# The down projections of a decoder layer by seven products of block pairs, with weight sums written over the weights

### What does this kernel compute?

```
h = x + 1/2 * rmsnorm((silu(n @ Wg) * (n @ Wu)) @ Wd) * g,   n = rmsnorm(x)        # first FFN
h = h + rmsnorm(mixer(rmsnorm(h) @ W_in) @ W_out) * g
h = h + 1/2 * rmsnorm((silu(n @ Wg') * (n @ Wu')) @ Wd') * g                        # second FFN
y = h + rmsnorm(sigmoid(h @ W_pg) * (p @ W_pp)) * g                                 # embedding
```

### What does the change do?

D1 and D2 take the rows in pairs of blocks. With A the hidden rows (upper index the block of the pair, lower the half of the 22 feature tiles) and B the halves of Wd (feature half, column half), a pair costs seven products of 11 matmuls in place of eight: A11 B11 (first), A12 B21 (second), S1 T1 (fifth), S2 T2 (sixth), S3 T3 (seventh), A22 T4 (fourth), S4 B22 (third). In the order of the program the first products of all four pairs come first, then the second, fifth and sixth of all pairs, then seventh, fourth and third pair by pair. The sums S1 to S4 and T1 to T4 are made by VectorE, S1 in `nT`, the others over `hmid`; T1 in free room of the ring, T2, T3 and T4 over the weights. The odd block of the first pass is still 44 matmuls. The rows of a pair are finished in the order 1, 0, 3, 2, 5, 4, 7, 6 (first pass: 8 before them), as is the order of the transposed copies. The same output is computed up to rounding.

The fills of Wd are laid out by quarters; fill 3 is issued before the end of the gate/up products, fill 4 takes the slot of the last gate/up weights. T1 needs fills 0, 1, 3 and 4, T2 also 5. VectorE's and ScalarE's programs have their steps for the pairs written out one by one: y1, y2, y3 are ScalarE's copies of a bank after the first, sixth and seventh product, c11, c12, c22 the additions of VectorE that complete a quarter of the result, sq its squares with the sum over the row, mean and rstd the small steps of the root, z the product of a quarter with the gain, h_even and h_odd the row updates.

```
+MAIN = {"11": 0, "21": 2, "12": 3, "22": 5}
+REST = {"11": (1, 0), "21": (1, 3), "12": (4, 0), "22": (4, 3)}
+DOWN_REST = (1, 4)
+HK = NFF // 2
+Q = range(4)
+CYB = (6, 7, 0, 1)
+CXB = (4, 5, 2, 3)
...
+        self.done = ([8] if self.odd else []) + [1, 0, 3, 2, 5, 4, 7, 6]
+        self.second = (1, 2, 3, 0) if self.odd else (0, 1, 2, 3)
+        self.fifth = (2, 3, 0, 1) if self.odd else (0, 1, 2, 3)
...
+            def product(i, q, bank, lhs, name, start):
+                for k in range(HK):
+                    ins = pe.matmul(bank_ap(bank), lhs(k), quarter(p, ffn, name, k, k + 1),
+                                    start=(start and k == 0), stop=(k == HK - 1), skip_group_check=True)
+                ins.then_inc(*pe_dn.up(p, st, i, q))
+            def first(q):
+                bank = start_on(CYB[q], dve_dn.done(p, st, "z21", q))
+                product(1, q, bank, lambda k: hm_pairs[:, k, q, 0, :], "11", True)
...
+            def sixth(q):
+                pe.wait_ge(*act_dn.done(p, st, "y1", q))
+                product(6, q, CYB[q], lambda k: hm_pairs[:, k, q, 0, :], "11", False)
+            def seventh(q):
+                pe.wait_ge(*act_dn.done(p, st, "y2", q))
+                product(7, q, CYB[q], lambda k: hm_pairs[:, k, q, 1, :], "12", False)
+            def fourth(q):
+                pe.wait_ge(*act_dn.done(p, st, "y3", q))
+                product(4, q, CYB[q], lambda k: hm_pairs[:, HK + k, q, 1, :], "21", False)
+            def third(q):
+                pe.wait_ge(*dve_dn.done(p, st, "c22", q))
+                product(3, q, CXB[q], lambda k: hm_pairs[:, HK + k, q, 0, :], "22", False)
...
+            landed(f0)
+            landed(f0 + 1)
+            pe.wait_ge(*dve_st.done(p, ffn, HK // 2, P.nsub - 1, "h12", 0))
+            for q in Q:
+                first(q)
+            landed(f0 + 2)
+            pe.wait_ge(*dve_st.done(p, ffn, LAST_PAIR, P.nsub - 1, "h12", 0))
+            if P.odd:
+                odd_half(0)
+            for q in P.second:
+                second(q)
+            if P.odd:
+                for i in (3, 4, 5):
+                    landed(f0 + i)
+                odd_half(1)
+            pe.wait_ge(*dve_dn.done(p, st, "s1", 1))
+            pe.wait_ge(*dve_dn.done(p, st, "t1"))
+            for q in P.fifth:
+                fifth(q)
+            pe.wait_ge(*dve_dn.done(p, st, "s2", 1))
+            pe.wait_ge(*dve_dn.done(p, st, "t2"))
+            for q in Q:
+                sixth(q)
+            pe.wait_ge(*dve_dn.done(p, st, "s3"))
+            pe.wait_ge(*dve_dn.done(p, st, "t3"))
+            seventh(0)
+            seventh(1)
+            pe.wait_ge(*dve_dn.done(p, st, "t4"))
+            fourth(0)
+            landed(f0 + 4)
+            landed(f0 + 5)
+            pe.wait_ge(*dve_dn.done(p, st, "s4"))
+            third(0)
+            seventh(2)
+            fourth(1)
+            third(1)
+            seventh(3)
+            fourth(2)
+            third(2)
+            fourth(3)
+            third(3)
+            ring["n"] = 4
...
+            def copy(q, i, name, bank, room):
+                act.wait_ge(*pe_dn.done(p, st, i, q))
+                act.activation(out=room, in_=bank, func=AF.Copy).then_inc(*act_dn.up(p, st, name, q))
...
+            def rstd(b, key):
+                s = stat_post[p, st, b]
+                act.wait_ge(*act_dn.done(p, st, "mean", b))
+                act.wait_ge(*act_dn.done(p, st, *key))
+                act.activation(out=s[:, 2:3], in_=s[:, 1:2], func=AF.Ln, bias=s[:, 0:1],
+                               scale=4.0 / D).then_inc(*act_dn.up(p, st, "ln", b))
+                act.wait_ge(*act_dn.done(p, st, "ln", b))
+                act.activation(out=s[:, 3:4], in_=s[:, 2:3], func=AF.Exp,
+                               scale=-0.5).then_inc(*act_dn.up(p, st, "rstd", b))
+            def sq11(q):
+                act.wait_ge(*dve_dn.done(p, st, "c11", q))
+                act.wait_ge(*pe_dn.done(p, st, 6, q))
+                act.wait_ge(*dve_dn.done(p, st, "s4"))
+                square(2 * q, 0, ("sq11", q), c11_room(q).rearrange("p (k s) -> p k s", k=4), down_junk(q))
+                mean(2 * q, ("sq11", q))
+            def sq22(q):
+                act.wait_ge(*dve_dn.done(p, st, "c22", q))
+                square(2 * q + 1, 0, ("sq22", q), nt_room(2 * q + 1),
+                       down_junk(q).rearrange("p j (two s) -> p j two s", two=2))
+                mean(2 * q + 1, ("sq22", q))
+            def sq21(q):
+                act.wait_ge(*pe_dn.done(p, st, 4, q))
+                square(2 * q + 1, 1, ("sq21", q), bank_ap(CYB[q]).rearrange("p (k s) -> p k s", k=4), down_junk(q))
+                rstd(2 * q + 1, ("sq21", q))
+            def sq12(q):
+                act.wait_ge(*dve_dn.done(p, st, "c12", q))
+                square(2 * q, 1, ("sq12", q), nt_room(2 * q),
+                       down_junk(q).rearrange("p j (two s) -> p j two s", two=2))
+                rstd(2 * q, ("sq12", q))
...
+            for q in Q:
+                y1(q)
+            if P.odd:
+                odd(0)
+                mean(P.odd, ("sqo", 0))
+                odd(1)
+                rstd(P.odd, ("sqo", 1))
+                squared(P.odd)
+            for q in Q:
+                y2(q)
+                sq11(q)
+            y3(0)
+            y3(1)
+            sq22(0)
+            sq21(0)
+            sq12(0)
+            squared(1)
+            y3(2)
+            squared(0)
+            sq22(1)
+            sq21(1)
+            sq12(1)
+            squared(3)
+            y3(3)
+            squared(2)
+            sq22(2)
+            sq21(2)
+            sq12(2)
+            sq22(3)
+            squared(5)
+            sq21(3)
+            squared(4)
+            sq12(3)
+            squared(7)
+            squared(6)
...
+            def s1():
+                dve.wait_ge(*dve_st.done(p, ffn, LAST_PAIR, P.nsub - 1, "h12", 0))
+                dve.wait_ge(*pe_st.done(p, ffn, LAST_PAIR, P.nsub - 1, 3, 1))
+                for i in range(2):
+                    tt(nT_pairs[:, 0:6 - i, :, i, :], A21[:, i::2], A22[:, i::2], ALU.add).then_inc(*dve_dn.up(p, st, "s1", i))
+            def s3():
+                dve.wait_ge(*dve_dn.done(p, st, "s1", 1))
+                tt(A21, A11, A21, ALU.subtract).then_inc(*dve_dn.up(p, st, "s3"))
+            def s2():
+                dve.wait_ge(*dve_dn.done(p, st, "s3"))
+                dve.wait_ge(*pe_dn.done(p, st, 1, 3))
+                for i in range(2):
+                    tt(A11[:, i::2], nT_pairs[:, 0:6 - i, :, i, :], A11[:, i::2],
+                       ALU.subtract).then_inc(*dve_dn.up(p, st, "s2", i))
+            def s4():
+                dve.wait_ge(*dve_dn.done(p, st, "s2", 1))
+                dve.wait_ge(*pe_dn.done(p, st, 2, P.second[-1]))
+                tt(A12, A12, A11, ALU.subtract).then_inc(*dve_dn.up(p, st, "s4"))
+            def t1():
+                fills_in(0, 1, 3, 4)
+                for k0, k1 in ((0, 8), (8, 10), (10, 11)):
+                    ins = tt(quarter(p, ffn, "t1", k0, k1), quarter(p, ffn, "12", k0, k1),
+                             quarter(p, ffn, "11", k0, k1), ALU.subtract)
+                ins.then_inc(*dve_dn.up(p, st, "t1"))
...
+            def c22(q):
+                dve.wait_ge(*act_dn.done(p, st, "y3", q))
+                dve.wait_ge(*pe_dn.done(p, st, 5, q))
+                room = nt_room(2 * q + 1)
+                tt(room, k8(bank_ap(CXB[q])), room, ALU.add).then_inc(*dve_dn.up(p, st, "c22", q))
+            def c12(q):
+                dve.wait_ge(*act_dn.done(p, st, "y2", q))
+                dve.wait_ge(*pe_dn.done(p, st, 3, q))
+                room = nt_room(2 * q)
+                tt(room, k8(bank_ap(CXB[q])), room, ALU.add).then_inc(*dve_dn.up(p, st, "c12", q))
...
+            def z21(q):
+                dve.wait_ge(*act_dn.done(p, st, "sq21", q))
+                if q:
+                    dve.wait_ge(*dve_post.done("h", p, st, 2 * q - 1))
+                tt(sg_t[:, 0, :], bank_ap(CYB[q]), gain(g)[:, 0:512]).then_inc(*dve_dn.up(p, st, "z21", q))
...
+            def h_even(q):
+                b = 2 * q
+                dve.wait_ge(*dve_dn.done(p, st, "z11", q))
+                dve.wait_ge(*dve_dn.done(p, st, "z12", q))
+                row_in(b)
+                rstd = stat_post[p, st, b][:, 3:4]
+                stt(h_t[:, b, 0:512], c11_room(q), rstd, h_t[:, b, 0:512], ALU.mult, ALU.add)
+                hi = k8(h_t[:, b, 512:1024])
+                stt(hi, nt_room(b), rstd, hi, ALU.mult, ALU.add).then_inc(*dve_post.up("h", p, st, b))
...
+            if P.odd:
+                zo(0)
+                s2()
+                c11(1)
+                c11(2)
+                t2()
+                c11(3)
+                c11(0)
+                s4()
+                t4()
+                zo(1)
+                dve.wait_ge(*dve_dn.done(p, st, "zo", 1))
+                h_from_sg(P.odd)
+                t3()
```

(66 more changed lines are left out.)

279 lines of the change are left out of this document (203 added, 76 removed).

### Where does the old version spend its time?

One profiled execution on the slowest core, in us unless ns is written; L12 is line 12 of the kernel. 1 busy time (PEld: TensorE's weight loads), 2 busy tenths in 40 slices (PEclk: granted clock), 3 DMA queues, 4 the chain that ended last, 5 costly groups with the idle time before them and its releaser, 6 DMA issues.

```text
span 1267.3 us, 21870 instructions; the slowest of 8 cores (1262.1 to 1267.3 us)
## 1 busy us (share of the span) xinstructions
PE 1227.1 (97%) x6873; PEld 665.3 (52%) x6952; DVE 769.6 (61%) x1186; ACT 556.1 (44%) x1215; POOL 94.2 (7%) x185
## 2 busy tenths in 40 slices
PE   8999999999999999999999999999999889999996
PEld 6567774455545677754444444444444334444443
DVE  3367761557688677734357667615567957771447
ACT  3335541444457355522168254414444724441237
POOL 2000010001000000010010000100010000001000
PEclk9999999999999999999999999999999999999999
DMA  9498449219824445468179975592496254548613
GB/s 210 95 219 185 71 72 146 50 26 178 137 46 79 89 76 88 73 104 143 31 155 266 230 114 82 86 149 48 86 166 117 53 98 68 95 76 138 116 25 133
DMA packets 88495, 140.08 MB, mean 111 GB/s; under 512 B 58304, under 2 KB 58560, under 8 KB 87872
## 3 DMA queue, kind: packets, MB, share of 16 engines
q0 software_dynamic: 25296, 90.25, 45.1%
q1 hardware_dynamic: 63088, 48.43, 14.7%
HBM read 206.03 MB, written 9.51 MB: 170 GB/s over the span
## 4 chain that ended last, share of the span: by engine, by line
PE 85%; DVE 6%; ACT 3%; issue 3%; DMA 2%; DVEq 0%; SPq 0%; ACTq 0%
PE ps L439 34%; PE ps L508 18%; PE ps L528 9%; PE ps L544 8%; PE ps L411 5%; PE ps L416 5%; PE ps L497 3%; PE ps L575 1%; DMA nT<-nbr 1%; PE ps L628 1%; DMA h<-xT 1%; DVE nT L1023 1%; DVE big L1026 1%; DVE nbr L1023 1%; DVE big L1023 1%
## 5 line engine op out<-in xcount | busy, mean ns | idle before, releaser
L439 PE MATMUL ps<-nT,ring 128*128 128x288 bf16 (+1 forms) x1622 | 269.5, 318 | 11.4 <-DVE big L1026 6.8
L439 PEld LDWEIGHTS ps<-nT,ring 128*128 128x128 bf16 x1632 | 159.2, 98 | 106.0 <-issue 17.3
L439 PE MATMUL ps<-ring 128*128 128x288 bf16 (+1 forms) x1215 | 205.6, 318 | 0.5
L508 PE MATMUL ps<-ring,big 128*128 128x512 bf16 x776 | 170.8, 379 | 0.8
L1463 POOL DMA_DIRECT2D ring<-w x170 | 89.9, 537 | 1074.4 <-PE ps L439 418.6
L1026 DVE TENSOR_TENSOR zsc<-ps,gains 128x1024 f32<-128x1024 f32 x51 | 62.2, 1220 | 171.3 <-ACT big L789 171.1
L439 PEld LDWEIGHTS ps<-ring 128*128 128x128 bf16 x1224 | 120.5, 98 | 69.1
L1026 DVE TENSOR_TENSOR zsc<-ps,zsc 128x288 f32<-128x288 f32 (+2 forms) x208 | 110.4, 545 | 50.6 <-PE ps L439 26.8
L789 ACT ACTIVATE big<-ps 128x1024 bf16<-128x1024 f32 x51 | 51.7, 1014 | 203.6 <-PE ps L528 104.5
L748 ACT ACTIVATE zsc<-ps 128x288 f32<-128x288 f32 (+1 forms) x204 | 95.7, 472 | 80.5 <-PE ps L439 61.7
L508 PEld LDWEIGHTS ps<-ring,big 128*128 128x128 bf16 x792 | 77.5, 98 | 93.4
(11 more groups left out here) (121 smaller groups left out, 1130.5 us busy)
## 6 DMA issues: line engine op xcount, KB each, us to landing
ring<-w POOLq DMA_DIRECT2D x170, 512.0 KB, 11.6
h<-x SPq DMA_DIRECT2D x17, 512.0 KB, 17.6
gains<-gain SPq DMA_DIRECT2D x12, 512.0 KB, 7.7
y<-big SPq DMA_DIRECT2D x12, 512.0 KB, 10.6
big<-xT SPq DMA_DIRECT2D x2, 2048.0 KB, 16.4
h<-xT SPq DMA_DIRECT2D x2, 1536.0 KB, 13.7
y<-zsc SPq DMA_DIRECT2D x4, 512.0 KB, 8.4
h<-xT SPq DMA_DIRECT2D x2, 768.0 KB, 6.7
```

The lines of the kernel that those rows point to most:

```text
L439: ins = pe.matmul(out, weight[:, m, 128 * k:128 * k + 128], tokens[:, k0 + k, :], start=(start and k == 0), stop=(k == 3), skip_group_chec ...
L508: ins = pe.matmul(out, lhs(k), slot(f0 + k // 4)[:, o:o + 512], start=(k == 0), stop=(k == nk - 1))
```

### How fast was the old version?

| | |
|---|---|
| median of 3 runs | 1268.32 us (1268.04 to 1268.81) |
| span of the profiled execution, slowest core | 1267.3 us (cores 1262.1 to 1267.3) |
| TensorE busy | 1227.1 us, 97% |
| VectorE, ScalarE busy | 769.6 us (61%), 556.1 us (44%) |
| chain that ended last | PE 85%, DVE 6%, ACT 3% |

### What happened to the run time?

The kernel now needs 1.0% more time.

The changed kernel takes 1.0104 times the kernel before (95% interval 1.0086 to 1.0122), 1281.5 us on 1268.3: slower by 13. The forecast was 1281. In many executions of the changed kernel, and in all of those of c0_changed, e5_banks, e6_all and e7_pairs, the cores of at least one die (a half of the chip, cores 0 to 3 or 4 to 7) ran at a lower granted clock, so for these four the spans of cores 0 to 3 are compared, from the executions in which these cores kept the higher clock, and the rows of after are those of its core 0.

What follows compares the result with a forecast made beforehand. TensorE, busy 97% of the 1267.3 us span, was taken as the bound. Terms 10.7 + 9.8 - 3.1 - 8.0 + 3.4 = +12.8 gave 1280.1; the runs' median stands 1.0 above the span, so 1281 us, range 1262 to 1293.

Steps and rivals of the forecast that it cites:

- Matmuls removed: In the four down stages: 44 matmuls fewer each, 9.5 us a stage, together 176 and 38.0 us.
- Sums cost nothing: Down stages: VectorE's eight sums, 3.1 us each, are covered by the first two products, so TensorE does not wait.
- Pace of a pair: First FFN's down: VectorE and ScalarE, chained by two round trips, need 14.1 us a pair; TensorE offers one every 7.1.
- First FFN, pass 1: First FFN's down to the mixer's first value tile, pass 1: TensorE waits exceed the cut, +10.7 us before clock loss.
- First FFN, pass 0: Same stretch in pass 0: the chain starts 9.5 us later and ends in ScalarE, +9.8 us before clock loss.
- Second FFN, pass 0: Down stage 9.5 us shorter, but the next pass's first x tile loads late and delays ScalarE: net -3.1 us.
- Last stage: Second FFN's down of pass 1 to the end: 9.5 us cut, about 1.5 lost at ScalarE's sigmoids, -8.0 us.
- Clock: TensorE slows to the 1.2 GHz level after long waits before the mixer's tiles; 1.7 us counts once a pass, +3.4.
- The rival "row work keeps pace": First FFN's down: ScalarE's steps run beside VectorE's, 9.2 us a pair, total 1242 us; decides below some 12; chance 0.18.

Runs made afterwards that it cites:

- c0_changed: The changed kernel itself, unedited, run again beside others on one chip: span 1278.0 us on cores 0 to 3, against 1265.1 for the kernel before.
- e5_banks: Changed kernel with pass 0's PSUM bank rotation advanced four banks ahead of the second FFN's gate/up: span 1282.9 us against 1278.0, cores 0 to 3.
- e6_all: Changed kernel with reordered row steps in the first FFN's down, earlier x tile load and the bank jump of e5_banks: span 1243.5 us, cores 0 to 3.
- e7_pairs: e6_all with TensorE's last products of the first FFN's down ordered by pairs, row steps to match: span 1237.8 us, cores 0 to 3.
- e3: Changed kernel with the weight sum T1 made twice in each down stage: 1285.2 us, ratio 1.0133 to the kernel before.
- e4: Changed kernel with most squares of the first FFN's down taken over 128 columns: 1262.1 us, ratio 0.9951 to the kernel before.
- e1: Changed kernel with ScalarE's and VectorE's steps of the first FFN's down in another order: 1249.7 us, ratio 0.9853 to the kernel before.
- e9: Changed kernel with reordered row steps, earlier x tile load, and pass 0's mixer starting on bank 0 instead of 4: 1240.3 us, ratio 0.9779.

### Why was the prediction right, and where not?

The time, the sign and the main cause were as forecast. By its steps:

- **Matmuls removed, 38.0 us.** 176 weight loads fewer, 66.5 us for 308 products where nothing waits. Right.
- **Sums cost nothing.** One sum of 5632 elements took 3.09 us (3.1 forecast), T1 ended 13.9 us after the stage's start (14.9 forecast; needed at 19.0). TensorE waits for none, and e3 shows the room left.
- **Pace of a pair, 14.1 us.** 13.7 and 14.0 us. e4 and e1 show the cause, the round trips.
- **First FFN, pass 1, +10.7 and clock 1.7.** +12.8 measured. The wait in the down was forecast at 3.6 and 2.5 more; it was 3.88 and 33 matmuls that took 3.1 us over 7.1; the second of the two waits did not show, its place was under these slow matmuls. Counted from the stage's start the first tile began at 79.4 (78.4 forecast), the second at 100.7 (100.6). The row names a step of ScalarE (L1068) for the end of the second wait, but TensorE's program does not wait for that step there: it waits for the copies of the c banks (L1062, over at 923.9) and for the transposed copy of block 6. This went out right behind the norm, which ended at 923.3, and landed 3.0 us later, at 926.4, 0.4 ahead of TensorE's start at 926.8. So the hand-over was the one forecast:

```profile
923.44 1.23 SPq L1989 DMA_TRANSPOSE nT<-nbr  x1
```

- **First FFN, pass 0, +9.8 and 1.7.** +10.5. TensorE's restart behind ScalarE's copies of the c banks (L1062, as forecast) came 104.2 us after the stage's start instead of 105.8.
- **Second FFN, pass 0, -3.1.** -4.1. The load went out 9.7 us late (9 forecast), landed after 8.1 (9.4), the squares waited 6.3 (7), and TensorE waited 2.6 us at the statistic on core 0 where 5 was reckoned. The term was mis-sized by 1.0.
- **Last stage, -8.0.** -7.8.
- **Clock, +3.4.** The level of 1.2 GHz shows behind each of the four long waits: a granted 0.53 and 0.55 of full speed in the first 3 us behind the waits of pass 0, 0.50 and 0.52 behind those of pass 1 (windows below). The second tile's stretch of pass 1 took 15.4 us for 63 matmuls that take 13.6 at 0.216 each: 1.8 lost, where 1.7 was reckoned. The price was taken from a row of one core (core 4); on the other seven cores of that execution the matmuls behind the same wait of 2.45 us ran at the full rate (below). That the drop came at each of the new waits was thus not in the row; it hung on their being longer, as the prediction said.
- **What failed:** the prediction held every stretch between the stages for unchanged. The two stretches with the second FFN's gate/up came out +3.4 and -2.9 us. In pass 0 it is the reset of the bank counter, which took the wait at the seven products from 2.45 to 4.53 us (e9, which undoes it, gives some 3 us back); for pass 1 the same cause is argued, not shown. The two nearly cancel, which is luck; neither was looked for.
- **The rival "row work keeps pace"** (1242, decided below 12 us a pair) did not come about with this change's order. With e1's it did, at 1249.7; e4's 11.2 us a pair gave 1262.1, faster than before, as the deciding point had it.

Clock windows of after, core 0 (the last figures: granted clock, DMA share, GB/s), behind the four waits and behind that inside the down of pass 1:

```profile
271.50:274.50 3.00, 3.00 (x11) 1.42 (x12) 1.02 (x2) 2.56 (x9) 0.00 (x0) 0.53 0.00 0
...
288.70:291.70 3.00, 2.99 (x11) 1.46 (x12) 2.90 (x7) 2.50 (x6) 0.00 (x0) 0.55 0.29 56
...
889.50:892.50 3.00, 2.97 (x8) 1.05 (x9) 1.18 (x2) 2.24 (x6) 0.00 (x0) 0.50 0.25 47
...
905.50:908.50 3.00, 2.78 (x7) 1.05 (x9) 1.02 (x2) 2.57 (x8) 0.00 (x0) 0.50 0.02 5
...
926.80:929.80 3.00, 2.97 (x8) 1.09 (x9) 3.00 (x6) 0.00 (x0) 2.54 (x5) 0.52 1.08 307
```

### What carries over to other kernels?

Fewer products help only as far as the engine that finishes them keeps up: write down, for one unit of work, the chain of hand-overs between the two row engines, not the sum of their busy times, and compare it with the pace at which TensorE offers units. If the chain is longer, first interleave two units in the lists of both engines; here that turned a loss of 13 us into a gain of 19 with not one operation changed, and with the load, the banks and the order by pairs it is 32. Look also at what the change moves without meaning to: a load queued behind the last copy, and the bank on which a rotation ends when its start is set anew.
